# A norm's sum of squares: GpSimd adds the chunks up, TensorE sums the total and the last block's chunks

**Trace summary.** How to read it: one execution, slowest core, us unless ns; L and a number is a source line. 1 busy time by engine, 2 the same in 40 slices (tenths; PEclk the granted TensorE clock), 3 DMA queues, 4 the chain that set the end, 5 groups by cost and what they waited for, 6 DMA issues and landing times.

```text
span 1766.4 us, 28630 instructions
## 1 busy us (share of the span) xinstructions
PE 1697.9 (96%) x11818; PEld 1522.1 (86%) x11818; DVE 1300.6 (74%) x1844; ACT 825.5 (47%) x1185; POOL 181.0 (10%) x160
## 2 busy tenths in 40 slices
PE   6999999999999999999999999969999999899999
PEld 3887776788788777988999999959999999699999
DVE  4788757887988877865578777796988778657453
ACT  3434642543234423545564545565636445456362
POOL 0323000111001100630110101021000020010000
PEclk9999999999999999999999999979999999999999
DMA  9532004233655556310347566535998856037552
GB/s 362 225 120 95 1 25 167 95 144 113 216 210 211 192 209 263 130 63 1 126 155 283 183 221 237 201 108 170 357 354 326 323 210 236 27 120 271 189 185 72
DMA packets 46577, 317.86 MB, mean 180 GB/s; under 512 B 5232, under 2 KB 6256, under 8 KB 12272
## 3 DMA queue, kind: packets, MB, share of 16 engines
q1 hardware_dynamic: 45936, 312.68, 48.9%
q0 software_dynamic: 512, 3.35, 0.5%
HBM read 314.96 MB, written 1.05 MB: 179 GB/s over the span
## 4 chain that ended last, share of the span: by engine, by line
PE 82%; DVE 10%; ACT 3%; issue 2%; POOL 2%; DMA 1%; DVEq 0%; ACTq 0%
PE PM L1579 22%; PE PM L1580 22%; PE PM L1581 22%; PE PO L1878 3%; PE PM L1838 2%; DVE acc L1020 2%; DVE wlo L986 2%; PE PX L1862 2%; PE PX L1749 1%; PE PO L1771 1%; DMA raw<-in_wl 1%; PE PX L1552 1%; PE PX L1804 1%; PE PO L1775 1%; DVE Hlo L1477 1%
## 5 line engine op out<-in xcount | busy, mean ns | idle before, releaser
L1579 PE MATMUL PM<-Hhi,whi 128*128 128x256 f32 (+1 forms) x1686 | 528.1, 313 | 6.3 <-DVE Hlo L1407 2.1
L1581 PE MATMUL PM<-Hhi,wlo 128*128 128x256 f32 (+1 forms) x1686 | 523.2, 310 | 0.0
L1580 PE MATMUL PM<-Hlo,whi 128*128 128x256 f32 (+1 forms) x1686 | 523.1, 310 | 0.0
L986 DVE TENSOR_TENSOR wlo<-raw,whi 128x2048 fp32r<-128x2048 f32 (+2 forms) x199 | 437.6, 2199 | 89.7 <-ACT whi L690 89.2
L690 ACT ACTIVATE whi<-raw 128x2048 fp32r<-128x2048 f32 (+3 forms) x204 | 365.4, 1791 | 141.5 <-PE PM L1581 94.8
L1579 PEld LDWEIGHTS PM<-Hhi,whi 128*128 128x128 f32 x1686 | 323.7, 192 | 35.5 <-issue 13.9
L1581 PEld LDWEIGHTS PM<-Hhi,wlo 128*128 128x128 f32 x1686 | 323.7, 192 | 16.4
L1580 PEld LDWEIGHTS PM<-Hlo,whi 128*128 128x128 f32 x1686 | 323.9, 192 | 16.1 <-issue 0.2
L1579 PE MATMUL PM<-Ghi,whi 128*128 128x256 f32 (+1 forms) x864 | 266.4, 308 | 0.8 <-DVE X L1166 0.8
L1581 PE MATMUL PM<-Ghi,wlo 128*128 128x256 f32 (+1 forms) x864 | 263.3, 305 | 0.0
L1580 PE MATMUL PM<-Glo,whi 128*128 128x256 f32 (+1 forms) x864 | 263.2, 305 | 0.0
(11 more groups left out here) (219 smaller groups left out, 2294.2 us busy)
## 6 DMA issues: line engine op xcount, KB each, us to landing
raw<-in_ada SPq DMA_DIRECT2D x104, 1024.0 KB, 4.9
raw<-in_wm SPq DMA_DIRECT2D x93, 1024.0 KB, 5.1
raw<-in_wl SPq DMA_DIRECT2D x68, 1024.0 KB, 4.9
raw<-in_wl SPq DMA_DIRECT2D x32, 704.0 KB, 4.2
raw<-in_wm SPq DMA_DIRECT2D x5, 768.0 KB, 4.3
raw<-in_wm SPq DMA_DIRECT2D x4, 704.0 KB, 4.1
X<-in_x SPq DMA_DIRECT2D x1, 2048.0 KB, 12.0
bias<-in_bias POOLq DMA_DIRECT2D x1, 2048.0 KB, 9.7
```

Of the source, the lines that this page charges most:

```text
L986: dve.tensor_tensor(wslot(wlo, i, usize(u)), slot_raw(n, usize(u)), wslot(whi, i, usize(u)).bitcast(F32), ALU.subtract)\
L1579: pe.matmul(out, st_hi, mv_hi, start=first, stop=False)
L1580: pe.matmul(out, st_hi, mv_lo, start=False, stop=False)
L1581: return pe.matmul(out, st_lo, mv_hi, start=False, stop=last)
```

**Starting point.**

| what | value |
|---|---|
| time, median of 3 runs | 1766.47 us (1765.92 to 1771.95) |
| the profiled execution: its time, its span | 1768.24 us, 1766.4 us |
| granted TensorE clock, mean | 0.988 |
| TensorE matmuls busy | 1697.9 us, 96% |
| VectorE busy | 1300.6 us, 74% |
| ScalarE busy | 825.5 us, 47% |
| GpSimd busy | 181.0 us, 10% |
| chain that ended last | PE 82%; DVE 10%; ACT 3%; issue 2%; POOL 2%; DMA 1% |
| transfers | 317.86 MB, mean 180 GB/s |

**Reference program.**

```python
def rms_norm(x, gain=None):
    xf = x.astype(jnp.float32)
    y = xf * lax.rsqrt(jnp.mean(xf * xf, axis=-1, keepdims=True) + EPS)
    if gain is not None:
        y = y * gain.astype(jnp.float32)
    return y.astype(x.dtype)

def first_block(...):
    for i in range(DEPTH):
        h = modulate(rms_norm(x, norm1_g[i]), sh1, sc1)
        hc = modulate(rms_norm(ctx, norm1_g[i]), csh1, csc1)
        ...
        x = x + g1 * (jnp.concatenate([...], axis=-1) @ w_out[i])
        x = x + g2 * conv_ffn(modulate(rms_norm(x, norm2_g[i]), sh2, sc2),
                              w_up[i], conv_w[i], conv_b[i], w_down[i])
        ...

def second_block(...):
    for layer in range(DEPTH):
        hn = modulate_2(rms_norm_2(h, norm1_g[layer]), sh1, sc1)
        ...
        h = h + g1[:, None, :] * y
        hn = modulate_2(rms_norm_2(h, norm2_g[layer]), sh2, sc2)
        h = h + g2[:, None, :] * sqrelu_mlp(hn, mlp_w1[layer], mlp_w2[layer])
```

**Patch.** For the fed norms (1 to 6 and 8) GpSimd adds each squared chunk into the first one's slot, in the order in which ScalarE writes them: chunks 1 to 5 for norms 1, 3 and 8, whose last unit writes chunks 6 and 7, and chunks 1 to 6 for norms 2, 4, 5 and 6, whose last unit writes chunk 7. It takes up the additions of a unit at the start of the next one, ahead of the low split of a weight block where it has one. TensorE no longer sums anything behind the units. At the norm it sums the total, for norms 4, 5 and 6 ahead of the matmuls that keep it busy, and then the chunks of the last unit. The squares use more of T: the total's slot stays, and the others take turns at three slots. ScalarE waits for an addition before it writes into a slot again, where it waited for a sum. Norm 0 is summed as before, in the same two slots.

```diff
--- before.py
+++ after.py
@@ -341,7 +341,7 @@
 
 
 SEMAPHORES = ["small", "x_in", "hi", "lo", "raw_used", "raw_split", "unit", "pm_act", "pm_dve", "aux", "aux_act", "aux_dve",
-              "silu_c", "mod", "sq", "sumsq", "sd", "rinv", "rspread", "xr", "hhi", "hlo", "xres",
+              "silu_c", "mod", "sq", "sqadd", "sumsq", "sd", "rinv", "rspread", "xr", "hhi", "hlo", "xres",
               "zsq", "zss", "zsd", "z", "ztr", "vcopy", "gel", "avn", "mixm", "othi", "otlo",
               "negm", "p", "pt_act", "pt_dve", "ptr", "pv", "snk", "snkx", "o", "ocs", "ocr", "ocss", "ocsd", "ocn",
               "cv1", "cvd", "silu", "prod", "ghi", "glo", "lg", "lx", "lxd", "lr", "la", "lm", "ls", "lh", "ly", "zn", "adap", "score", "sadd", "cstdma", "rowsdma", "mixdma", "biasdma", "cmb",
@@ -502,9 +502,16 @@
         def hslot(k):
             return tslot((0, 1, 3)[k % 3])
 
-        def sqslot(k, W):
-            a = 1024 + k % (1024 // W) * W
-            return T[:, a:a + W]
+        def added(n):
+
+
+            return 6 if n in (1, 3, 8) else 7
+
+        def sqslot(n, k, W):
+            if n == 0:
+                return tslot(2 + k % 2)
+            j = 1 + (k - 1) % 3 if k else 0
+            return tslot((2, 3, 0, 1)[j]) if W == 512 else T[:, 1024 + j * 256:1280 + j * 256]
 
         def by_token(n):
 
@@ -639,6 +646,15 @@
                     pool.dma_start(bsb[64 * hh:64 * hh + 64, :], bass.AP.partition_broadcast(src, 64))\
                         .then_inc(*tick("mixdma", ("bs", l, hh), 16))
 
+            def add_squares(u):
+                n, W = fed_norm(u), 512 if u["T"] == 512 or fed_norm(u) == 2 else 256
+                for k in chunks_of(u):
+                    if 0 < k < added(n):
+                        if k > 1:
+                            pool.wait_ge(*at("sqadd", (n, k - 1)))
+                        pool.wait_ge(*at("sq", (n, k)))
+                        pool.tensor_tensor(sqslot(n, 0, W), sqslot(n, 0, W), sqslot(n, k, W), ALU.add).then_inc(*tick("sqadd", (n, k)))
+
             load_mix(0)
             for step in PROGRAM:
                 if step[0] == "norm":
@@ -653,6 +669,8 @@
                 if step[0] == "unit":
                     u = UNITS[step[1]]
                     i = u["i"]
+                    if i and fed_norm(UNITS[i - 1]) is not None:
+                        add_squares(UNITS[i - 1])
                     if i + 2 in POOL_SPLIT:
                         w = i + 2
                         size = usize(UNITS[w])
@@ -696,10 +714,11 @@
                         act.wait_ge(*at("xres", (n, k)))
                     else:
                         act.wait_ge(*at("x_in", 0))
-                    d = 1024 // W
-                    if k >= d:
-                        act.wait_ge(*at("sumsq", (n, k - d)))
-                    act.activation(sqslot(k, W), X[:, k * 512:k * 512 + W], ACT.Square).then_inc(*tick("sq", (n, k)))
+                    if n and k >= 4:
+                        act.wait_ge(*at("sqadd", (n, k - 3)))
+                    elif n == 0 and k >= 2:
+                        act.wait_ge(*at("sumsq", (n, k - 2)))
+                    act.activation(sqslot(n, k, W), X[:, k * 512:k * 512 + W], ACT.Square).then_inc(*tick("sq", (n, k)))
 
 
             act.wait_ge(*at("small", "feat"))
@@ -1759,21 +1778,22 @@
                 ins.then_inc(*tick("aux", key))
 
             def sumsq(n, k, W):
-                if k == 0:
+                first = k == 0
+                if first:
                     if n in (1, 3, 8):
                         st = {1: "L0", 3: "L1", 8: "M1"}[n]
                         g = attention_steps(st)[-1]["grp"]
                         pe.wait_ge(*at("pm_dve", ("PO", st, g)))
                     elif n:
                         pe.wait_ge(*(at("xr", last_piece(n - 1)) if by_token(n - 1) else at("sd", n - 1)))
-                pe.wait_ge(*at("sq", (n, k)))
+                pe.wait_ge(*(at("sqadd", (n, added(n) - 1)) if n and first else at("sq", (n, k))))
                 if not by_token(n):
-                    pe.matmul(PO[:, 0:W], ones, sqslot(k, W), start=(k == 0), stop=(k == 7)).then_inc(*tick("sumsq", (n, k)))
+                    pe.matmul(PO[:, 0:W], ones, sqslot(n, k, W), start=first, stop=(k == 7)).then_inc(*tick("sumsq", (n, k)))
                     return
                 nt = W // 128
                 for t in range(nt):
-                    ins = pe.matmul(PO[:, 2 * t:2 * t + 2], sqslot(k, W)[:, t * 128:t * 128 + 128], ones[:, 0:2],
-                                    start=(k == 0 and t == 0), stop=(k == 7 and t == nt - 1))
+                    ins = pe.matmul(PO[:, 2 * t:2 * t + 2], sqslot(n, k, W)[:, t * 128:t * 128 + 128], ones[:, 0:2],
+                                    start=(first and t == 0), stop=(k == 7 and t == nt - 1))
                 ins.then_inc(*tick("sumsq", (n, k)))
 
             def spread(n, W):
@@ -1950,6 +1970,7 @@
             for step in PROGRAM:
                 if step[0] in ("norm", "attn"):
                     if step[0] == "norm" and late:
+                        sumsq(*late.pop(0))
                         warm(("sum", step[1]), WARM_SUM.get(step[1], 0))
                     for a in late:
                         sumsq(*a)
@@ -1986,7 +2007,8 @@
                         ada_columns(v)
                     n = fed_norm(u)
                     if n is not None:
-                        late = [(n, k, 512 if u["st"] == "L0" or n == 2 else 256) for k in chunks_of(u)]
+                        W = 512 if u["st"] == "L0" or n == 2 else 256
+                        late = [(n, 0, W)] + [(n, k, W) for k in range(added(n), KD)] if chunks_of(u)[-1] == KD - 1 else []
         return C.seen
```

**Effect.** The edit hardly moved the run time (-0.34%).

The changed kernel takes 1763.11 us (median of 9 runs, 1760.42 to 1765.06) beside 1768.56 us for the kernel before in the same comparison (9 runs, 1765.92 to 1772.22). The ratio is 0.9966, with a 95% interval from 0.9956 to 0.9976: faster by 5.5 us between the medians, 0.34% by the ratio. The profiled execution after has a span of 1759.7 us.

A forecast was written before the change was run, and what follows sets the result against it. Where TensorE ends last, chunk sums in its stream were taken to be on the path. Removing them gives 5.7, 7.3, 3.8 and 1.2 us, 18 us in all; less 2 to 4 us, this predicts 1751.5 us, range 1744 to 1762 us.

The forecast's parts named there:

- 2 to 4 us for what doesn't come through: Whole kernel: 2 to 4 us taken off the gain for delayed weight splits, VectorE slower beside GpSimd, and transfers not keeping up.
- The sum ahead of this term: Units before the last one, all fed norms: sums taken out of TensorE's stream give 18 us, before any deduction.
- delayed splits of weights on GpSimd: On GpSimd: splits of weights begin behind an addition; one of three losses sharing 2 to 4 us, not priced alone.
- what transfers cost: Transfers that kept up with TensorE may not once it is faster; one of three losses sharing 2 to 4 us.
- strongest way to the other side: Additions late or slowing VectorE where it ends last, total awaited 2 to 3 us at seven ends: 1776 us; slower: 0.04.
- Norm 1: forecast 1.2 us shorter: Norm 1: four wide chunk sums, 3.9 us, go; counted as 1.2 us because VectorE's accumulation holds 46.9% of the chain.
- Norm 2: forecast 5.7 us: Layer 0's down projection, second half: TensorE alone is the chain; removing six chunk sums of 0.97 us gives 5.7 us.
- Norms 4, 5 and 6: forecast 7.3 us: Norms 4, 5 and 6: six chunk sums go at each, 2.1 to 2.7 us each, 7.3 us together.
- about 0.45 us for one chunk's sum: With 256 tokens: a chunk's sum is four short matmuls between two matmuls of a unit, about 0.45 us.
- Norms 3 and 8: forecast 1.9 us each: Norms 3 and 8: four chunk sums go at each, 1.9 us each, 3.8 us together.
- nobody would wait for an addition: GpSimd's 39 additions: 0.7 to 1.8 us each, less than a TensorE unit; total wanted a unit later, so no waiting.

**Why the prediction was wrong.**

The prediction was 1751.5 us, a gain of 15 us, with 1744 to 1762 us as its range. The kernel took 1763.11 us and gained 5.5 us. The direction was right, and the forecast gain was more than twice the measured one. Stretches are compared below between the same two VectorE instructions in two traces.

**The main cause: GpSimd's additions stop VectorE.** VectorE accumulates the modulation rows in instructions of 128x512. One that begins while a 128x512 addition runs on GpSimd took 1.78 us and not 0.74; a first product, which an accumulation starts from, took 1.53 us and not 0.48. Nine of the eleven additions of this width met one of them, and VectorE was busy 1312.5 us after and 1300.6 before with the same instructions. With the additions left out, and TensorE's sums out as in the change, the kernel took 1753.9 us (0.992 of before), against 1763.1 us (0.9966): the additions cost 8 to 9 us of the 13 to 14 that removing the sums gives. With the additions put beside all of TensorE's old sums the kernel was slower than before, 1.0031 (1.0019 to 1.0043).

**"2 to 4 us for what doesn't come through" was the term that failed.** The forecast named VectorE beside a busy GpSimd as one of several small losses in it, and gave it no price; the measured price is 8 to 9 us. The sum ahead of this term was 18 us and the kernel gained 5.5, so all that didn't come through was 12.5 us. Of the other losses named with it, delayed splits of weights on GpSimd cost nothing, as no instruction waited for one; what transfers cost was not told apart. With the additions left out the gain was 13 to 14 us, and 3.5 of the 4 to 5 us that this lacks of the 18 lie at norm 1. The forecast's strongest way to the other side, 1776 us, had VectorE slowed where it ends last, which came true, and the total waited for at seven norms, which happened at none. It was given as a rival and not put into the sum. The price stood in the trace of before. In layer 0 GpSimd multiplies tiles of 128x512, and seventeen of these 22 multiplies meet one of VectorE's accumulations or first products; the line's own row tells it, with a longest duration of more than twice the median:

```profile
L1020 DVE SCALAR_TENSOR_TENSOR acc<-raw,silc,acc x356: 734/744/1784, 94.4 to 1611.2; 128x512 f32<-128x512 f32 x178
```

Ten of these 356 took 1.55 to 1.78 us. Nine of the ten began inside one of GpSimd's wide multiplies, and the tenth inside an addition of 128x512 that the kernel before already has. Eleven wide additions at about a microsecond would have given 11 us of VectorE's time, to be read against where VectorE ends last.

**Norm 1: forecast 1.2 us shorter, measured 5.1 us longer.** This is the largest miss, 6.3 us. The forecast saw that the chain there is VectorE's, 46.9% in accumulations, and still counted a third of the 3.9 us of sums as gain. Without the sums and without additions, VectorE's rows were there at the same time as before, to 0.02 us: taking out the sums gave nothing. Two losses lie in the 5.1 us. One accumulation and two first products grew by 1.04 to 1.05 us each, 3.1 us straight on the path. And TensorE's wait for VectorE had grown from 1.49 us to 8.12 us, because 3.5 us of sums no longer stood ahead of it and VectorE was 3.1 us later; in it the clock fell from 2.4 to 1.2 GHz, and what follows took 2.0 us longer. With the sums out and no additions the wait was 4.99 us, the clock fell as well, and that made the stretch 2.3 us longer, with every accumulation at its old 0.75 us. With norm 1 alone summed by TensorE as before, the stretch took 79.22 us as before, and the kernel 1754.5 us (0.9925, 0.9905 to 0.9945).

**Norm 2: forecast 5.7 us, measured 2.9 us.** The size of the sums was right: with the additions left out the stretch gave 5.95 us. Here TensorE was alone in the chain before, with VectorE busy 43.5 of 56 us. The six wide additions took 6.2 us of VectorE's time. Put beside TensorE's old sums they cost nothing at all (86.05 us against 86.04), but once the sums were gone TensorE ran into VectorE, with waits of 0.7 and 1.4 us, and 3.1 us of the gain went back. The step that failed is to have read who ends last from the trace of before and kept it for the kernel after.

**Norms 4, 5 and 6: forecast 7.3 us, measured 2.8, 3.6 and 2.1 us, 8.5 together.** This step held. The narrow additions stop VectorE for 0.24 to 0.48 us where they meet it at all, and TensorE doesn't wait for VectorE there; with the additions left out norms 4 to 6 gave 2.6, 3.6 and 2.5 us. A part of norm 5's number isn't the sums: with all sums kept and the additions beside them that stretch was 0.95 us shorter too. The forecast read about 0.45 us for one chunk's sum; in the timeline of the kernel before it takes 0.37 us, from its first matmul at 1046.70 us to the next matmul of the unit at 1047.07.

**Norms 3 and 8: forecast 1.9 us each, measured 0.35 and 2.5 us.** The forecast counted four chunks; five go (the trace of norm 3 has 20 matmuls fewer, four to a chunk), and at 0.37 us each that is 1.9 us, so its number is right by luck, with a count too low and a price too high. The measured ones have the clock in them. In norm 3 the clock was 0.97 before and 0.94 after. Two kernels had 1.00 there: 55.28 us with all sums kept and the additions beside them, 53.49 us with the sums out and norm 1 alone as before. At the same clock the sums are thus worth 1.8 us. Norm 8's 2.5 us came with a clock of 1.00 against 0.98 before; with norm 1 as before it had 0.98 and gave 1.4 us.

**That nobody would wait for an addition was right and beside the point.** No instruction waited on a semaphore for one. What stood still was an engine that has nothing to do with the norm.

**What stays open.** The last attention took 2.0 us more in the changed kernel, 2.0 without the additions and 3.4 with norm 1 alone as before. The clock over the stretch was 0.94, 0.94 and 0.92 there, and 0.98 before; with all sums kept and the additions beside them it was 0.98 as well, and the stretch 0.5 us shorter. None of its instructions is changed. One trace of each can't say whether that is chance or a consequence of the attention starting at another moment. Nor was TensorE given other work in norm 1's wait with the additions in place, so the 2.0 us of the clock are read from the traces and not from a kernel of their own.

**What to carry to other kernels.**

An engine that is idle 90% of the time isn't free if its instructions stop another. Before work moves to GpSimd, look in the trace for VectorE instructions that already overlap GpSimd's, and compare the longest duration of their line with the median; multiply the difference by the number of new instructions and weigh it where VectorE ends last, now or once the bottleneck has been made faster. Work that seems to lengthen TensorE's stream may be filling a wait for another engine: taking it out there gives nothing and can cost the clock, so take it out only in the stretches where TensorE itself ends last. Here that means norm 2 and the norms of 256 tokens, and not norm 1. A short stretch should be compared at the same granted clock: at norm 3 the clock hid all but 0.35 us of a gain of 1.8.

**What the runs showed of the hardware.**

- Who begins first decides which engine stands. An addition of 128x512 alone took 1.29 us; issued while an accumulation ran, 1.61 to 1.67 us, and the next accumulation then took 1.78 us in place of 0.74, ending 0.55 us after the addition. Additions of 128x256 took 0.73 us alone and up to 2.54 us behind a split of 128x2048 (2.28 us), which itself kept its length. Where the two starts lie 0.01 us apart the record does not tell who was first: in the trace of before eight first products have the earlier start by that much, and it was they that took 1.58 to 1.59 us, beside wide multiplies of 1.29 to 1.30 us.
- Which VectorE instructions were stopped: the accumulation with two inputs in SBUF (0.74 to 1.78 us), the first product with one such tensor of 128x512 (0.48 to 1.54 us), and a subtraction of 128x1408 (1.61 to 1.86 us). The residual's update, with one input in PSUM and one in SBUF, ran beside additions at its usual 0.48 us in the three cases where they overlapped. The Trainium skill, page SBUF — State Buffer, section "SBUF: two separate sides", states a pair of ports that VectorE and GpSimd share and that the first of them holds for its whole instruction, with VectorE's part in it limited to instructions in a two-port mode, or with two SBUF inputs against a GpSimd instruction that reads SBUF. These traces agree in which instructions stood: 1.78 us for the accumulation, 0.48 us for the update. They do not show the mode of the first product.
- TensorE's clock: after waits of 4.6, 5.0 and 8.1 us in norm 1 it was at 1.2 GHz for some of the 20 us from 284 us on in each trace (mean 0.83, 0.83 and 0.74), after 1.5 us it stayed at 2.4 GHz. The length of the wait does not settle it alone: a second wait in norm 1, of 2.7 us, is in all five traces, and just behind it the clock was lower in four of them (0.83 over the 10 us from 308 us in the kernel before) and full in the one with norm 1 alone as before. The Trainium skill, page TensorE: Matmul & The Clock Gate, section "What's actually happening", names these two levels and says that recent activity sets which is granted; the five traces fit that.
